# Eight-core hybrid encoder trunk: weight pieces stored contiguously, weight keeping spread over uses, norms split into three stages, filter taps spread

**Profile.** The page is one execution under the profiler, slowest core; times in us unless marked ns, Lnnn a source line. Parts: engine busy times, 40 slices in busy tenths (PEclk is TensorE's granted clock), DMA queues, the critical chain, the costliest instruction groups (busy, mean ns, idle before and its releaser), DMA issues.

```text
span 2923.7 us, 39596 instructions; the slowest of 8 cores (2901.6 to 2923.7 us)
## 1 busy us (share of the span) xinstructions
PE 2689.4 (92%) x13650; PEld 1284.5 (44%) x13650; DVE 1570.6 (54%) x2360; ACT 781.9 (27%) x1313; POOL 326.0 (11%) x529
## 2 busy tenths in 40 slices
PE   5899978999997799999999999999999999999688
PEld 3466533444443344444444444444444444444343
DVE  3421397864365535486436845377354955369422
ACT  3331213222132122323213222233223222231221
POOL 3011112111021010100101010001101001010000
PEclk8999999999998999999999999999999999999899
DMA  9559999986599986644445344444444435443332
GB/s 222 91 120 137 149 203 196 144 166 178 151 202 197 202 200 204 173 169 163 169 162 177 137 152 173 160 164 157 154 175 169 153 140 185 151 145 141 122 126 108
DMA packets 158164, 474.10 MB, mean 162 GB/s; under 512 B 9200, under 2 KB 103920, under 8 KB 124816
## 3 DMA queue, kind: packets, MB, share of 16 engines
q1 hardware_dynamic: 56928, 362.06, 36.4%
q0 software_dynamic: 101040, 109.50, 25.6%
HBM read 500.29 MB, written 63.96 MB: 193 GB/s over the span
## 4 chain that ended last, share of the span: by engine, by line
PE 79%; DMA 6%; DVE 6%; issue 5%; ACT 2%; POOL 1%; DVEq 0%; ACTq 0%; POOLq 0%
PE ps L361 78%; DMA sb_wr<-w_up 4%; DMA sb_wr<-w_in 2%; DVE sb_acc L857 2%; PE ps L431 1%; DVE sb_Fall L883 1%; ACT sb_hA L434 1%; DVE sb_pb L875 1%; POOL sb_rsd L405 1%; DVE sb_Fall L879 0%; ACT sb_hnt L415 0%; DVE sb_acc L853 0%; DVE sb_h L720 0%; DVE sb_stats L599 0%; DVE sb_hnt L419 0%
## 5 line engine op out<-in xcount | busy, mean ns | idle before, releaser
L361 PE MATMUL ps<-sb_hA,sb_wr 128*128 128x512 bf16 (+1 forms) x4480 | 890.3, 362 | 45.1 <-ACT sb_hA L434 36.7
L361 PE MATMUL ps<-sb_hB,sb_wr 128*128 128x512 bf16 x3200 | 722.5, 388 | 73.5 <-DMA sb_wr<-w_up 38.6
L857 DVE SCALAR_TENSOR_TENSOR sb_acc<-sb_hc,sb_cw,sb_acc 128x512 f32<-128x512 bf16 x960 | 659.5, 744 | 0.0
L361 PEld LDWEIGHTS ps<-sb_hA,sb_wr 128*128 128x128 bf16 x4480 | 442.4, 99 | 486.9 <-issue 72.8
L361 PE MATMUL ps<-sb_wr,sb_actT 128*128 128x512 bf16 (+1 forms) x2812 | 619.7, 380 | 10.3 <-DMA sb_wr<-w_in 10.3
L361 PEld LDWEIGHTS ps<-sb_hB,sb_wr 128*128 128x128 bf16 x3200 | 316.1, 100 | 464.3 <-issue 111.9
L747 DVE TENSOR_TENSOR sb_actT<-ps,sb_Fall 128x512 bf16<-128x512 f32 (+1 forms) x366 | 241.0, 659 | 420.5 <-PE ps L361 397.0
L745 ACT ACTIVATE sb_Fall<-ps 128x512 f32<-128x512 f32 (+1 forms) x374 | 214.3, 574 | 925.4 <-PE ps L361 722.0
L720 DVE TENSOR_TENSOR sb_h<-ps,sb_h 128x512 f32<-128x512 f32 (+1 forms) x260 | 166.0, 685 | 499.1 <-PE ps L361 499.0
L361 PEld LDWEIGHTS ps<-sb_wr,sb_actT 128*128 128x128 bf16 (+1 forms) x2812 | 272.6, 98 | 347.7 <-issue 27.1
L415 ACT ACTIVATE sb_hnt<-sb_h 128x1024 bf16<-128x1024 f32 (+1 forms) x163 | 170.7, 1057 | 278.2 <-DVE sb_h L720 273.7
(11 more groups left out here) (96 smaller groups left out, 1043.1 us busy)
## 6 DMA issues: line engine op xcount, KB each, us to landing
sb_wr<-kept SPq DMA_DIRECT2D x221, 1024.0 KB, 6.3
sb_wr<-kept SPq DMA_DIRECT2D x48, 896.0 KB, 5.5
kept<-sb_wr SPq DMA_DIRECT2D x38, 1024.0 KB, 12.0
sb_g<-grow SPq DMA_DIRECT2D x40, 512.0 KB, 8.8
sb_wr<-w_in POOLq DMA_DIRECT2D x18, 1024.0 KB, 23.4
sb_wr<-w_gate POOLq DMA_DIRECT2D x18, 1024.0 KB, 19.5
sb_wr<-w_up POOLq DMA_DIRECT2D x18, 1024.0 KB, 21.1
sb_h<-x SPq DMA_DIRECT2D x33, 512.0 KB, 11.3
```

The lines of the kernel that those rows point to most:

```text
L361: P.pe(lambda e: e.matmul(out, lhsT, rhs, start=start, stop=stop), reads=reads, writes=[("ps", bank)])
L857: P.dve(lambda e: e.scalar_tensor_tensor(out=at, in0=src, scalar=col, in1=at, op0=ALU.mult, op1=ALU.add), reads=[("hc", c), "cw", ("acc", ...
```

**Starting point.**

| | before |
|---|---|
| time, two runs | 2923.97 and 2956.36 us (median 2940.17) |
| profiled execution, own time | 2925.32 us |
| its span, slowest core | 2923.7 us (all cores 2901.6 to 2923.7) |
| PE busy | 2689.4 us (92%), 13650 matmuls |
| VectorE / ScalarE / GpSimd busy | 1570.6 / 781.9 / 326.0 us |
| granted TensorE clock, mean | 0.966 |
| DMA: cast and output queue | 101040 packets, 109.50 MB, 25.6% of 16 engines' span |
| DMA: SyncE's queue | 56928 packets, 362.06 MB, 36.4% |
| cast load of 1 MB piece, issue to landing | 19.5 to 23.4 us |
| kept load of 1 MB piece | 6.3 us |

**Task.**

```python
# D_MODEL 1024, D_FF 2816, BATCH 4, SEQ 8192; everything float32
def swiglu(h, wg, wu, wd): return (silu(h @ wg) * (h @ wu)) @ wd

# layer 0: mixers A (gated, 128-position blocks) and B (trailing means over 2/4/8/16)
z = rmsnorm(h, g0) @ even_w_in                  # 1024 -> 1536
u, v, zb = gelu(z[:, :512]), gelu(z[:, 512:1024]), z[:, 1024:]
ya = u * (W_s @ layernorm(v) + b_s)             # per head, 128x128
yb = ((trailing_mean(zb) - zb) @ w_pool) * scale
h = h + concat(ya, yb) @ even_w_out
h = h + swiglu(rmsnorm(h, g1), ...)             # 1024 -> 2816 -> 1024
# layer 1: mixers C (31-tap causal depthwise filter) and D (3 taps)
z = rmsnorm(h, g2) @ odd_w_in                   # 1024 -> 2560
yc = silu(layernorm(dwconv31(z[:, :512] * sigmoid(z[:, 512:1024])) + b))
yd = z_b * dwconv3(z_c * z_x)
h = h + concat(yc, yd) @ odd_w_out
h = h + swiglu(rmsnorm(h, g3), ...)
out = rmsnorm(h, g4)
```

**Patch.**

- The host cuts all weights into the ring's pieces, so that a cast load reads one contiguous array of 128 rows, up to 16 KB each, where it read rows of 2 KB (1 KB for one kind of piece).
- Which use stores a piece for later is spread over the first four uses, where most were stored at the second. Counted from the two functions, cast loads go from 90 to 121.
- Of the first two tiles, one group of 512 hidden columns is worked with shared weights, not two.
- A norm has three steps (square, scale, transposes) that are staged over the blocks; both halves of an output projection are taken block by block, so that a block is finished early. Transposes that came in one run are placed between blocks or pieces.
- At the start only the first piece and tile are loaded; the rest is issued after the first block's transposes.
- Taps enter the list after half of the channel groups and are taken at other rates (3, 1, 1 in the odd projection where it was 0, 4, 2).
- At the end the last tile's layer norm lies within the down projection ahead, and the output norm of the tile before it within the next up projection.

```diff
-JOINT = 2
+JOINT = 1
+KPARTS = ((0, 8), (8, 15), (15, 22))
+def _weight_units():
+    out = []
+    for name, n in (("in0", 1536), ("out0", D), ("in1", 2560), ("out1", D)):
+        out += [("kn", name, None, c, 512) for c in range(0, n, 512)]
+    for lead in range(2):
+        for c in range(0, 2560, 512):
+            out += [("kn", "gate", lead, c, 512), ("kn", "up", lead, c, 512)]
+        out.append(("gu", lead))
+        out += [("down", lead, half, k0, k1) for half in range(2) for k0, k1 in KPARTS]
+    return out
...
 def _keep_use(u):
-    if u == ("kn", "in1") + u[2:] or u == ("kn", "out1") + u[2:]:
+    if u[1] in ("in0", "out0"):
+        return 1 if u[1] == "in0" else 0
+    if u[1] == "out1":
         return 2
-    if u[1] in ("in0", "out0") or (u[1] in ("gate", "up") and u[2] == 0 and u[3] < JOINT * 512):
-        return 0
-    return 1
+    if u[1] == "in1":
+        return 2 if u[3] < 1024 else 3
+    if u[0] == "down":
+        if u[1] == 0:
+            return 1 + u[2]
+        return {0: 1, 8: 2, 15: 3}[u[3]]
+    if u[0] == "gu":
+        return 1 + u[1]
+    j = u[3] // 512
+    if u[2] == 0:
+        return 0 if j < JOINT else 1 + j % 2
+    return 1 + (2 * j + (u[1] == "up")) % 3
...
+        P.dma("pool", lambda e, d=wring[s][:, 0:total], a=w_d.ap()[UNIT_AT[u]][:, 0:total]: e.dma_start(out=d, in_=a),
+              f"w{s}", writes=[("w", s, 0), ("w", s, 1)])
+    hold = []
     def lookahead():
-        while issued[0] < released[0] + NSLOT:
+        while not hold and issued[0] < released[0] + NSLOT:
...
-    def norm_scale(hap, keys, np_, gs, dst, dkeys):
-        s = hn_ctr[0] % NHN
+    def hnkeys(s):
+        return [("hnt", s)] if s < NHN else [("pb", 0), ("pb", 1)]
+    def norm_square(hap, keys, np_, slot=None):
+        s = hn_ctr[0] % NHN if slot is None else slot
         r = rs_ctr[0] % 8
         rs_ctr[0] += 1
+        if slot is None:
+            hn_ctr[0] += 1
         junk = hnt[s]
         P.act(lambda e: e.activation(out=junk[0:np_, :], in_=hap, func=AF.Square, scale=1.0 / 32,
                                      accum_out=rsd[0:np_, 8 + r:9 + r]),
-              reads=keys, writes=[("hnt", s), ("ss", r)])
+              reads=keys, writes=hnkeys(s) + [("ss", r)])
         rstd_from(rsd[0:np_, 8 + r:9 + r], np_, ("ss", r), r)
-        P.dve(lambda e: e.scalar_tensor_tensor(out=dst if dst is not None else junk[0:np_, :], in0=hap,
+        return s, r
+    def norm_scale(hap, keys, np_, gs, s, r, dst=None, dkeys=None):
+        P.dve(lambda e: e.scalar_tensor_tensor(out=dst if dst is not None else hnt[s][0:np_, :], in0=hap,
                                                scalar=rsd[0:np_, r:r + 1], in1=gbuf[gs][0:np_, :],
                                                op0=ALU.mult, op1=ALU.mult),
-              reads=keys + [("rsd", r), ("g", gs)], writes=dkeys if dst is not None else [("hnt", s)])
-        hn_ctr[0] += 1
-        return s
+              reads=keys + [("rsd", r), ("g", gs)], writes=dkeys if dst is not None else hnkeys(s))
...
-    def pipelined(todo, between=None, ahead=2):
+    def pipelined(todo, between=None):
         n = len(todo)
-        for i in range(min(ahead, n)):
-            todo[i][0]()
-        for i in range(n):
-            if i + ahead < n:
-                todo[i + ahead][0]()
-            todo[i][1]()
-            if between is not None:
-                between(i)
+        for i in range(n + 2):
+            if i < n:
+                todo[i][0]()
+            if 0 < i <= n:
+                todo[i - 1][1]()
+            if i > 1:
+                todo[i - 2][2]()
+                if between is not None:
+                    between(i - 2)
+    def split_norm(t, gi):
+        todo = norm_tasks(t, gi)
+        for k in range(2):
+            for x in todo:
+                x[k]()
         prefetch_g()
-    def split_norm(t, gi):
-        todo = norm_tasks(t, gi)
-        for i, (scale, trans) in enumerate(todo):
-            if i >= NHN:
-                break
-            scale()
-        prefetch_g()
-        later = []
-        for i, (scale, trans) in enumerate(todo):
-            def one(i=i, trans=trans):
-                trans()
-                if i + NHN < len(todo):
-                    todo[i + NHN][0]()
-            later.append(one)
-        return later
+        return [x[2] for x in todo]
+    def staged(todo):
+        at = [0]
+        def step():
+            i = at[0]
+            at[0] += 1
+            for k in range(3):
+                if 0 <= i - k < len(todo):
+                    todo[i - k][k]()
+        return step
...
+        v_rest()
+        v_pend.append(lambda: P.dve(lambda e: e.tensor_scalar(
+            out=va, in0=Fp[vt][:, 0:512], scalar1=mv[:, 2 * i:2 * i + 1], scalar2=rsd[:, 16 + i:17 + i],
+            op0=ALU.subtract, op1=ALU.mult), reads=[kF(vt), ("mv", i), ("rsd", 16 + i)], writes=vk))
+
...
+    def both_halves(name):
+        views = []
+        for half in range(2):
+            (view,), wk = use(("kn", name, None, half * 512, 512))
+            views.append((view, wk))
+        return views
     def out_even(ts, before=None, after=None):
-        for half in range(2):
-            (view,), wk = use(("kn", "out0", None, half * 512, 512))
-            for t in ts:
-                if half == 0 and before is not None:
-                    before(t)
-                for b in blocks_of(t):
+        views = both_halves("out0")
+        for t in ts:
+            if before is not None:
+                before(t)
+            for b in blocks_of(t):
+                for half, (view, wk) in enumerate(views):
                     out_block(t, b, half, view, wk, emix(t), ecols(t, b), emix_keys(t, b))
-                if half == 1 and after is not None:
-                    after(t)
-            done()
+                if after is not None:
+                    after(t, b)
+        done(2)
...
-    def in_odd(t, np_cx=4):
+    def in_odd(t, rate, late=()):
...
+        def taps(cs):
+            for j in range(CK):
+                for c in cs:
...
+            if c % 2:
+                taps((c - 1, c))
+            pump(rate[0])
...
-            pump(np_cx)
+            pump(rate[1])
+            if c > 1 and late:
+                late.pop(0)()
...
+    hold.append(1)
+    def start_rest():
+        hold.clear()
+        for dst, src, key in ((wpool, wpool_d, "wpool"), (pgen, pgen_d, "pgen"), (pfirst, pfirst_d, "pfirst"),
+                              (pprev, pprev_d, "pprev")):
+            ccast(dst[:].rearrange("p g d -> p (g d)"), src.ap(), key)
+        lookahead()
+        P.raw_wait("sp", "w0", 16)
+        load_tile(1)
...
+            if t == 0 and i == 0:
+                start_rest()
-        if t == 0:
+        if t == 1:
+            v_rest()
...
+    def after_out(t, b):
+        if t == 1 and b < 2:
+            step1[0]()
+        step1[t]()
     out_even([0, 1], before_out, after_out)
+    step1[1]()
+    prefetch_g()
+    pre = [x[2] for x in norm1[1][3:]]
...
+    step2 = staged(tasks)
+    ffn_down(0, 0, 1, each=lambda b: step2())
+    step2()
     prefetch_g()
-    todo = [t[1] for t in tasks[3:]]
+    todo = [x[2] for x in tasks[4:]]
...
+    in_odd(0, (4, 4, 3))
...
-            out_odd(i)
-            run(todo)
+            def after_odd(b):
+                if b < 3:
+                    todo.pop(0)()
+                if b == 2:
+                    run(todo)
+            out_odd(i, after_odd)
             if i + 2 < NT:
                 load_tile(i + 2)
-            todo = split_norm(i, 3)
-            in_odd(i + 1)
-            run(todo)
+            in_odd(i + 1, (3, 1, 1), split_norm(i, 3))
         else:
-            ln_rest()
-            final_out(i - 1)
-            tasks = norm_tasks(i, 3)
-            def last_odd(b):
-                tasks[b][0]()
-                if b > 0:
-                    tasks[b - 1][1]()
-            out_odd(i, last_odd)
-            tasks[-1][1]()
+            step3 = staged(norm_tasks(i, 3))
...
+            if i + 1 == NT and fc == 3:
+                final_out(i - 1)
...
+            def mid1(pi):
+                if pi == 0:
+                    todo.pop(0)()
+                elif pi == 1:
+                    run(todo)
+            ffn_down(i, 1, 1, mid=mid1)
             final_out(i)
         elif nxt:
             ffn_down(i, 1, 0, mid=lambda pi: pump(len(bg)))
             ln_copies()
-            ffn_down(i, 1, 1)
+            ffn_down(i, 1, 1, mid=lambda pi: ln_rest() if pi == 0 else None)
...
+    def rows(w):
+        k = w.shape[0] // 128
+        return w.reshape(k, 128, w.shape[1]).transpose(1, 0, 2).reshape(128, -1)
+    w_units = np.zeros((len(UNITS), 128, SLOT), f)
+    for i, u in enumerate(UNITS):
+        if u[0] == "kn":
+            w = gate[u[2]] if u[1] == "gate" else up[u[2]] if u[1] == "up" else named[u[1]]
+            w_units[i] = rows(w[:, u[3]:u[3] + u[4]])
+        elif u[0] == "gu":
```

(152 more changed lines are left out.)

23 lines of the change are left out of this document (9 added, 14 removed).

**Outcome.** The edit saved 4.9% of the run time.

The kernel after takes 2785.13 us (median of 11 runs), the one before 2923.68 us (10 runs). The ratio is 0.9511, with a 95% interval of 0.9473 to 0.9549: 4.9% faster. Some executions of either kernel ran a die at a lower granted clock; the ratio leaves them out. The profiled execution has a span of 2782.1 us beside an own time of 2783.65 us.

What follows compares the result with a forecast made beforehand. TensorE was taken to bound the kernel, busy 2689.4 of 2923.7 us; gains of 45 + 20 + 17 + 12 + 12 + 13 = 119 us, less 15 for new waits, gave 2924 - 104 = 2820 us, between 2775 and 2885.

Steps and rivals of the forecast that it cites:

- Weight traffic: Cast loads and stores meeting in one tile: contiguous rows and spread stores remove 45 us of waits, 20 more from the clock.
- The feared opposite: Rival: cast loads bound by bytes, so 121 fill DMA engines for four tiles; weight waits stay or grow; about 2885 us.
- Scaled blocks: Norms: staging and placing transposes between blocks removes about half of TensorE's 35.1 us wait for scaled blocks, 17 us.
- Copied transposes: Norms: staging and placing transposes between blocks removes a third of TensorE's 36.7 us wait for copied transposes, 12 us.
- Gated product: Odd projection: 23.1 us of waits come from four taps behind each group; with one tap, 12 us go.
- The end: Last tile's layer norm, 16.0 us in one wait, moves into a down projection: 13 us gained.
- New waits: 15 us given back: ring held at the start, more casts late, two output projection pieces released together.

**Why the prediction was right, and where its terms were not.**

The forecast was 2820 us, 2775 to 2885, faster. Measured were 2785.13: inside, 35 us better than the forecast. The main cause of the gain is that TensorE no longer stands still, and no longer slows its clock, for two things: weight loads in the second tile, and the last copy of a run of transposes in every tile. Putting the transposes alone back into runs cost 60.4 us of span, putting both weight changes back 48.8, the end 19.7, the taps 5.5. These come to 134.4 us beside the 141.6 that were won, but they do not divide it up exactly, as will be said at the end of this section. By place, as medians over four cores, the three main ones fit: in the second tile 45.5 us were won and undoing the weights cost 37.0; in the steady part behind it 47.5 were won and undoing the transposes cost 43.0; at the end 28.1 and 23.4.

- **Weight traffic (45 us of waits, 20 of clock forecast).** The mechanism was right, the term too large. With both weight changes undone the kernel was 48.8 us slower, not 65: 37.7 us idle and 11.0 of slower clock. Waits for weights fell from 55.8 to 23.5 us, 32 and not 45, and the 55.8 had 10.3 us in them that were the wait for the first piece of all, which this change could not take away. Spreading the stores also moved some load on: it cost 10 us in the third tile. The feared opposite, that a cast load is bound by its bytes so that 121 of them fill the engines longer, did not come: with rows of 2 KB the same 140.96 MB cost 955 us of all sixteen engines, contiguously 798. Both parts were needed: rows alone put back cost 34.9 us, the old store uses alone 25.4, the latter with the same bytes and less DMA time in all (1665 us for 1750). About 9 of these 25.4 were a longer wait for constants at the start, with another and unexplained cause; 24.8 us lay in the second tile, and 10 were won back in the third. A cast is bound to GpSimd's queue (the Trainium skill, "DMA: Bandwidth & Descriptors", section "SWDGE vs HWDGE vs iDMA"); this kernel's traces agree, all casts stand on that queue.
- **Scaled blocks (17 of 35.1 us forecast to go).** This step failed: the wait was 40.0 us after. Most of it stands in the first 60 us, where TensorE waited 16.6 us for scaled blocks and 10.3 for the first weight piece before, 26.9 together, and 28.0 and nothing for that piece after. So the waiting at the start stayed and changed its name. The prediction had taken the 35.1 us for waits that staging a norm can shorten. What sets the start was not isolated. The rows of the first 60 us, before and then after:

```profile
PE ps L431 <- DVE sb_hnt L419: 16.6, 5, 11.4
PE ps L361 <- DMA sb_wr<-w_in: 10.3, 1, 10.3
```

```profile
PE ps L452 <- DVE sb_hnt L442: 28.0, 7, 10.8
```

- **Copied transposes (12 of 36.7 us forecast).** The most undersized term. The wait vanished, and not a third of it. Each of its 14 waits was at most 2.9 us, which looks too small to matter, but in steady state most stood in windows of 50 us with a mean granted clock of 0.97. With only the placement undone the kernel lost 34.7 us to idleness and 25.7 more to matmuls at the lower clock; 17 of 20 such waits were followed by a stretch at half clock. The clock has two levels, 1.2 and 2.4 GHz, by the Trainium skill ("TensorE: Matmul & The Clock Gate", section "What's actually happening"); the traces agree, on the cores compared here every granted value is 0.5 or 1, and the values between are means over a stretch. The forecast had priced the clock for the weights alone, with 20 us; in all 36.8 came.
- **Gated product (12 of 23.1 us forecast, by fewer taps).** 19 us went, but not by the taps: with the old taps and placed transposes only 5.5 us came back, while with late transposes and the new taps the same place had waits again, eight with 20.8 us in all, under the name of the copy. Before, the copy had ended only 0.6 to 1.0 us ahead of the gated product at six of the seven waits, and the profile names the last. So this step failed too, in its cause: most of each wait was the late transposes' and not the taps'.
- **The end (13 us forecast).** Undersized: the trace gained 27.2 us in its last 650 matmuls, and 19.7 us of span (23.4 in those matmuls) went again when the end was undone. I had counted the one wait of 16.0 us, not the shorter ones for scaled blocks behind it (15.1 us before, 3.7 after) nor the clock, 0.72 in that window before:

```profile
PE ps L431 <- DVE sb_hnt L419: 15.1, 3, 9.3
```

```profile
2750.00:2800.00 50.00, 25.11 (x109) 11.32 (x110) 20.98 (x25) 17.53 (x26) 8.35 (x20) 0.72 0.27 95
```

- **New waits (15 us forecast).** One of 8 us came: the wait for the feed-forward product `actT`, 13.0 to 21.1 us, all where VectorE works off the first tile's taps, seven behind each step of the up projection. That it comes of the one shared column group, which leaves those taps other steps to lie in, was not tried. That more casts run late, which this term feared, cost the 10 us in the third tile; they are in the 48.8 already.

So the total came out better than the forecast because two terms were too small, the transposes together with the gated product (24 us forecast, 60.4 and 5.5 measured) and the end (13 and 19.7), while one was too large (65 and 48.8) and one did not come (17). That the time lay inside the range is in part luck: these misses offset each other.

Not isolated: the start, the shared column group and the block-by-block order of the output projections. Their effect is not the 7 us that the sums leave. Up to matmul 1300 (of 13650) 9.4 us were won that none of the four parts explains, and from there to 3900 the weights and the transposes cost 28.5 us when undone where only 7.1 had been won; whether one of the untried parts loses time there or the two overlap stays open.

**What to carry to other kernels.**

Price a short wait of TensorE by its clock as well: in a steady part of this kernel 20.2 us of such waits, about 2.8 us each, brought 11.6 us of slower matmuls. Do not end a run of transposes right before the matmuls that read them; put them between blocks of other work, since here the copies took ScalarE 1.0 us each. When transfers are near the limit, look at what falls into the same tile rather than at the total: the schedule with 85 us less of DMA time was the slower one, by 24.8 us in the second tile. And where two producers end close together at one wait, the named one is not evidence against the other; undo one alone.

**What the runs showed of the hardware.**

The cast queue moved the same bytes in 16% less of the DMA engines' time when the source was contiguous (798 us against 955), with about a sixth of the packets (22752 against 133296). Idle times of 2.8 us, each followed by dense matmuls, went with granted clocks of 0.97 over 50 us, as in this window of before and not in most of those of after:

```profile
1200.00:1250.00 50.00, 47.22 (x236) 22.00 (x235) 27.74 (x33) 21.44 (x36) 11.52 (x16) 0.97 0.75 226
```

That pauses between bursts cost throughput through the clock is also the Trainium skill's ("TensorE: Matmul & The Clock Gate", section "A second HAM failure mode: psum-queue depth-cycling"), told there of another cause. In this kernel the price shows as busy time of the same 13650 matmuls, 2677.1 us with the transposes in runs against 2651.4 with them placed between other work.
